# Dense layers of a two-block transformer: separate stages joined into two streams of weight units, with one norm taken into the stream

### What does this kernel compute?

```python
# end of block one
h = rmsnorm(x, norm_g[2]) * (1 + sc_f) + sh_f
u = causal_conv3(h @ ffn_up)                    # 1024 -> 2 x 2816
f = (silu(gate) * val) @ ffn_down               # 2816 -> 1024
x = x + g_f * rmsnorm(f, norm_g[3])
# block two: first feed forward, then the mixer's columns
h = rmsnorm(x, ffn1_norm)
x = x + 0.5 * (silu(h @ w_gate) * (h @ w_up)) @ w_down
h = rmsnorm(x, mix_norm); p = h @ w_in          # 12 tiles of 128 columns are "in_2a"
...
# after the mixer
x = x + y @ w_out
h = rmsnorm(x, ffn2_norm)
x = x + 0.5 * (silu(h @ w_gate) * (h @ w_up)) @ w_down
```

### Which lines change?

`Ring` takes the place of `Stream`: its units are those of several layers in a row, with the same 4 raw slots, 2 buffers and lead of 2 units, and `chain_stage` writes one block in which each layer (`ConvLayer`, `ProjectLayer`, `GluLayer`, `SumLayer`, `ColumnLayer`) says per unit what each engine does. All of it is written out unit by unit, without loops. The stages from `conv_up` to `in_2a` become one stage `dense` (with `ffn_n` in it), and `out2`, `ffn2_up`, `ffn2_down` become `ffn2`. Down layers have 24 units of 8, 8 and 6 tiles in place of 16 of 11. The first unit of a layer waits for its input: the down layers for the hidden tiles of each third, `in_2a` and `ffn2`'s up layer for `lo_made` tile by tile; the root's sum comes behind their first unit.

The norm ahead of the first gated layer (`AddAndScale`) now writes h = x times gain, without the root; its first two units are multiplied together, tile by tile as h is made, with a sum of squares behind each tile; the root comes after these products and is applied to the results (as `ffn2_up` did before).

```diff
+class Ring:
+    def load_others(self, sp):
+        for u in range(RAW, len(self.all)):
+            sp.wait_ge(self.split, u - RAW + 1)
+            self.load_unit(sp, u)
+    def round_hi(self, act, u):
+        kt = self.tiles(u)
+        act.wait_ge(self.loaded[u % RAW], self.landed[u])
+        if u >= PAIRS:
+            act.wait_ge(self.done, u - PAIRS + 1)
...
+def chain_stage(nc, old, name, layers, slots_of=None, load_next=None):
...
+            for u, (layer, v) in enumerate(ring.all):
+                pe.wait_ge(ring.split, u + 1)
+                layer.by_tensor(pe, v)
...
+            for u, (layer, v) in enumerate(ring.all):
+                if v == 0:
+                    layer.open_scalar(act)
+                if u + LEAD < units:
+                    ring.round_hi(act, u + LEAD)
+                layer.by_scalar(act, v)
...
+class AddAndScale:
+    def tensor(self, pe, layer):
+        pe.wait_ge(self.y_sums.added, KD)
+        pe.matmul(self.banks[:, 0], self.ones[:], self.y_sums.total[:], start=True, stop=True).then_inc(self.y_summed, 1)
+        keep_streaming(pe, layer.bank(2), UNTIL_SQUARES)
+        pe.wait_ge(self.ring.split, layer.first + 2)
+        for k in range(KD):
+            pe.wait_ge(self.lo_made, k + 1)
+            for v in range(2):
+                mm = three_products(pe, layer.bank(v), self.ring.weights(layer.first + v, k), layer.rhs(k), k == 0, k == KD - 1)
+                if k == KD - 1:
+                    mm.then_inc(self.ring.done, 1)
+            pe.wait_ge(self.squared, k + 1)
+            pe.matmul(self.banks[:, 1], self.ones[:], self.squares[:, k % 2], start=k == 0, stop=k == KD - 1)\
+              .then_inc(self.used, 1)
+    def scalar(self, act):
+        act.wait_ge(self.y_summed, 1)
+        self.root(act, self.banks[:, 0], self.y_rstd, self.y_rooted)
+        for k in range(KD):
+            act.wait_ge(self.added, k + 1)
+            act.activation(self.pair[0][:, k], self.x_t[:, k], ACT.Identity, scale=self.gain(k)).then_inc(self.hi_made, 1)
...
+            act.activation(self.squares[:, k % 2], self.x_t[:, k], ACT.Square).then_inc(self.squared, 1)
+    def scalar_root(self, act):
+        act.wait_ge(self.used, KD)
+        self.root(act, self.banks[:, 1], self.rstd, self.rooted)
...
+        layers = chain_stage(nc, old, "dense", [conv_up, conv_down, up, down, in_2a], load_next=lambda sp: load_2c(sp))
...
+            layers = chain_stage(nc, old, "ffn2", [out2, up, down], slots_of=gates)
```

More of the change, by code:

```diff
@@ L427, in sum @@
         pe.wait_ge(self.const, 2)
+        if self.squares is not None:
+            pe.wait_ge(self.squares.added, KD)
         pe.matmul(self.psum[:, 0], self.ones[:], self.total[:], start=True, stop=True).then_inc(self.summed, 1)
@@ new lines, with place, by_pool, constants @@
+class Layer:
+    def place(self, s):
+        pass
+    def by_pool(self, pool, v):
+        pass
+    def constants(self, dve):
+        pass
+    def open_scalar(self, act):
+        pass
+    def open_vector(self, dve):
+        pass
+    def wait_products(self, eng, v):
+        eng.wait_ge(self.ring.done, self.first + v + 1)
+    def multiply(self, pe, v, out, tiles, opens=True, closes=True, ready=None):
+        first, end = tiles
+        for k in range(first, end):
+            if ready is not None:
+                pe.wait_ge(ready, k + 1)
+            mm = three_products(pe, out, self.ring.weights(self.first + v, k - first), self.rhs(k),
+                                opens and k == first, closes and k == end - 1)
+        return mm
@@ L2338, in conv_hidden @@
+def chain_stage(nc, old, name, layers, slots_of=None, load_next=None):
+    with Stage(nc, name, old) as s:
+        ring = Ring(s, layers, None if slots_of is None else slots_of.raw)
+        yield ring.load_first if slots_of is None else lambda sp: ring.load_into_slots_of(slots_of, sp)
+        ring.place(s)
+        for layer in layers:
+            layer.place(s)
+        units = len(ring.all)
         block = s.block()
@@ L2348, in _ @@
         @block.scalar
         def _(act):
[L2350 to L2361, removed]
@@ L2377, in _ @@
-            rounds_ahead(dve, st.units, lambda u, j, r: st.split_lo(dve, u, j, r), convolve)
+            for layer in layers:
+                layer.constants(dve)
+            for u in range(LEAD):
+                ring.split_lo(dve, u)
+            for u, (layer, v) in enumerate(ring.all):
+                if v == 0:
+                    layer.open_vector(dve)
+                if u + LEAD < units:
+                    ring.split_lo(dve, u + LEAD)
+                layer.by_vector(dve, v)
         @block.gpsimd
@@ L2390, in _ @@
[L2390 to L2463, removed]
-                         between=None if roots is None else roots.wait)
-        @block.gpsimd
-        def _(pool):
-            pool.sem_inc(hidden_lo, 2)
-            def lower(t, b, r):
-                if roots is not None:
-                    pool.wait_ge(gated, t + 1)
-                    pool.tensor_tensor(gate[:, b], gate[:, b], roots.rstd[:], ALU.mult).then_inc(gate_scaled, 1)
-                pool.wait_ge(hidden_hi, t + 1)
-                pool.tensor_tensor(tile_of(hidden[1], t), product[:, b], tile_of(hidden[0], t).bitcast(F32),
-                                   ALU.subtract).then_inc(hidden_lo, 1)
-            rounds(pool, KF, 2, lower)
@@ L3302, in second_block @@
-        first_feed_forward(nc, old, A, x_t, cols["ffn1_norm_2"], h, y, y_gain, total, ends, open_mixer)
+        qa = mix_rstd = mix_tok = None
+        with Pair(nc, "ffn_hidden", KF) as hidden, nc.sbuf_tensor("dense_gate", [P, 2, T], F32) as gate, \
+                nc.sbuf_tensor("dense_mixed", [P, 2, 2, T], F32) as mixed, \
+                nc.sbuf_tensor("dense_product", [P, 2, T], F32) as product, \
+                nc.sbuf_tensor("dense_squares", [P, 2, T], F32) as squares, \
+                nc.sbuf_tensor("dense_ones", [P, P], F32) as ones, nc.sbuf_tensor("dense_eps", [P, 1], F32) as eps:
+            pass
```

477 lines of the change are left out of this document (365 added, 112 removed).

### Where does the old version spend its time?

The page is one execution under the profiler, slowest core; times in us unless marked ns, Lnnn a source line. Parts: engine busy times, 40 slices in busy tenths (PEclk is TensorE's granted clock), DMA queues, the critical chain, the costliest instruction groups (busy, mean ns, idle before and its releaser), DMA issues. The chain is left out here.

```text
span 2431.1 us, 30354 instructions
## 1 busy us (share of the span) xinstructions
PE 2276.7 (94%) x11006; PEld 1823.6 (75%) x11006; DVE 1069.7 (44%) x1987; ACT 925.5 (38%) x1387; POOL 371.3 (15%) x378
## 2 busy tenths in 40 slices
PE   5999987998999999899999999997899999999999
PEld 3678775784888778488878787864778877888787
DVE  6774545544454422422223333665663334333222
ACT  2234224445555422444322213323674424434311
POOL 0010432320222200011110002032340000222200
PEclk7999998998999999899999999998999999999999
DMA  8651301111333141233333234211203322333331
GB/s 285 232 152 35 118 21 31 62 36 35 103 95 95 52 143 48 69 95 95 96 108 96 64 78 117 61 35 42 70 19 92 98 82 83 95 95 96 105 95 58
DMA packets 350045, 211.91 MB, mean 87 GB/s; under 512 B 21708, under 2 KB 330114, under 8 KB 349917
## 3 DMA queue, kind: packets, MB, share of 16 engines
q1 hardware_dynamic: 348955, 209.84, 29.0%
q10 hardware_dynamic: 995, 0.82, 0.1%
HBM read 206.48 MB, written 9.24 MB: 89 GB/s over the span
## 5 line engine op out<-in xcount | busy, mean ns | idle before, releaser
L227 PE MATMUL ffn_up_psum<-h_hi,ffn_up_w_hi 128*128 128x512 f32 x704 | 274.4, 390 | 0.1
L229 PE MATMUL ffn_up_psum<-h_hi,ffn_up_w_lo 128*128 128x512 f32 x704 | 273.9, 389 | 0.0
L228 PE MATMUL ffn_up_psum<-h_lo,ffn_up_w_hi 128*128 128x512 f32 x704 | 273.9, 389 | 0.0
L331 DVE TENSOR_TENSOR ffn_up_w_lo<-ffn_up_raw,ffn_up_w_hi 128x1024 fp32r<-128x1024 f32 x88 | 107.7, 1225 | 325.4 <-ACT ffn_up_w_hi L327 325.4
L327 ACT ACTIVATE ffn_up_w_hi<-ffn_up_raw 128x1024 fp32r<-128x1024 f32 x88 | 93.1, 1060 | 164.6 <-PE ffn_up_psum L229 161.2
L227 PEld LDWEIGHTS ffn_up_psum<-h_hi,ffn_up_w_hi 128*128 128x128 f32 x704 | 132.1, 188 | 28.5 <-DVE ffn_up_w_lo L331 1.0
L229 PEld LDWEIGHTS ffn_up_psum<-h_hi,ffn_up_w_lo 128*128 128x128 f32 x704 | 132.1, 188 | 27.6
L228 PEld LDWEIGHTS ffn_up_psum<-h_lo,ffn_up_w_hi 128*128 128x128 f32 x704 | 132.1, 188 | 27.5 <-issue 0.2
L227 PE MATMUL ffn_down_psum<-ffn_hidden_hi,ffn_down_w_hi 128*128 128x512 f32 x352 | 137.9, 392 | 0.0
L228 PE MATMUL ffn_down_psum<-ffn_hidden_lo,ffn_down_w_hi 128*128 128x512 f32 x352 | 137.3, 390 | 0.0
L229 PE MATMUL ffn_down_psum<-ffn_hidden_hi,ffn_down_w_lo 128*128 128x512 f32 x352 | 137.2, 390 | 0.0
(11 more groups left out here) (671 smaller groups left out, 5331.0 us busy)
## 6 DMA issues: line engine op xcount, KB each, us to landing
conv_up_raw<-in_ffn_up_dram SPq DMA_DIRECT2D x44, 512.0 KB, 3.7
ffn_up_raw<-in_ffn_w_gate_dram SPq DMA_DIRECT2D x44, 512.0 KB, 3.7
ffn_up_raw<-in_ffn_w_up_dram SPq DMA_DIRECT2D x44, 512.0 KB, 3.7
ffn_down_raw<-in_ffn_w_down_dram SPq DMA_DIRECT2D x32, 704.0 KB, 4.4
late_slots<-in_ada_w_dram SPq DMA_DIRECT2D x16, 1024.0 KB, 6.0
branches_raw<-in_w_in_dram SPq DMA_DIRECT2D x24, 512.0 KB, 3.6
down_raw<-in_ffn_down_dram SPq DMA_DIRECT2D x16, 704.0 KB, 4.3
mod_slots<-in_ada_w_dram SPq DMA_DIRECT2D x4, 2048.0 KB, 20.6
```

The source lines that it names most:

```text
L227: pe.matmul(out, w_hi, r_hi, start=start, stop=False)
L228: pe.matmul(out, w_hi, r_lo, start=False, stop=False)
L229: return pe.matmul(out, w_lo, r_hi, start=False, stop=stop)
L331: dve.tensor_tensor(self.lo[:, j % PAIRS], self.raw[:, j], self.hi[:, j % PAIRS].bitcast(F32), ALU.subtract)\
```

### What were the times without the change?

| | us |
|---|---|
| median of 3 runs | 2435.7 |
| lowest, highest run | 2433.01, 2436.46 |
| profiled execution: span from first to last instruction | 2431.1 |
| TensorE busy in it | 2276.7 |
| mean granted clock of TensorE | 0.967 |

### What did the forecast say?

TensorE bounds the kernel, with 83.1 us lost at six layer borders. Gains there sum to 58.6 us: span 2431.1 to 2372.5, plus 4.6 to the median, 2377.1 us; 8 in 10 from 2368 to 2391.

### Did it help?

Run time went down by 2.5%.

The changed kernel takes 2373.57 us (median of 4 runs, 2373.04 to 2374.61), the kernel before on the same chip 2434.95 us (4 runs, 2433.01 to 2436.46): ratio 0.9745, 95% interval 0.9731 to 0.9759, 61.4 us faster. Forecast were 2377.0 us with 2368 to 2391. The profiled executions differ by 59.7 us (spans 2431.1 and 2371.4); the sum had 58.6.

The account below looks back on a forecast made before the run.

Parts of the forecast that it names:

- the sum: Both streams: gains of 14.0, 14.8, 6.8, 8.65, 7.1 and 7.3 us at six borders add to 58.6 us.
- Plain borders: Layer borders outside the norm: convolution, second and last up to down regain 14.0, 6.8 and 7.3 us, at cost 0.
- The cover that was named: Convolution up to down: TensorE has two units of 5.44 us while the late hidden tile needs 7.0 us.
- The root's sums: Down to mixer's columns and out to up: inline sums cost 2.3 and 1.0 us, so 8.65 and 7.1 gained.
- The norm: Ahead of the first gated layer: 21.2 us lost over four units where 36.0 were, gain 14.8 us.
- I take it to be low until E + 15.4: Norm: TensorE's clock stays low for 5.8 us of the tiles, in which 1.35 tiles are done.
- E: Norm: the end of the last down product, from which the prediction counts its times in us.
- rival 2: Norm's chain: table switches dearer than the rows show, a drain of 4 x 1.3 us, giving 2382 us; chance 0.05.
- Rival 1: Norm: TensorE stays at its lower clock throughout, eight tiles at 4.3 us, 13.7 us more, 2391 us; chance 0.12.
- Rivals 3 and 5: Borders keep part of their loss, 2388 us, chance 0.07; streams as slow as the stages, 2436, chance 0.02.
- Rival 4: Straight-line code feeds TensorE or ScalarE too slowly over 156 units; at 0.5 us each 2455 us; chance 0.04.
- From span to median: Whole kernel: the median lies 4.6 us above the profiled span and stays so, making 2372.5 into 2377.1 us.

### Why was the prediction right, and where it was off?

The direction and the size were right, and so was the mechanism at the plain borders. At the norm the gain came out by errors that cancel, which is luck. By its own steps:

- *Plain borders.* Right: three of five lose nothing. The cover that was named is real: where it is taken away, the convolution's border costs 9.7 us with loads ahead and 13.6 without, the gated one 6.6. The prediction put the cost without cover at "7.0 us" for the convolution, from the tail and one rounding; it left out the wall itself (a start of the next stage, the split, the half clock), and was 2.7 us short.
- *The root's sums.* Forecast 2.3 and 1.0 us, measured 1.9 and 1.0. The eight small ones took 0.95 us at full clock where the earlier trace rows have 1.71.
- *The norm.* Gain 14.8 us as forecast. The step that failed is "I take it to be low until E + 15.4": the low stretch was 3.4 us long, came at E + 2.9 and ended ahead of the first tile. It cost 0.9 us on y's sum, not 2.8 on tiles. Against that the first pair was ready at E + 10.9, not 9.6: 0.9 us of the clock and 0.4 us in VectorE's and ScalarE's turns. The third unit started at E + 30.25 (forecast 31.0). The fourth followed 6.99 us behind it, not 6.5: Silu's table load (1.28 us) lay on the path, where the prediction had it under VectorE's scaling (0.68). The fifth began at E + 42.8 (forecast 43.0). Tiles were 2.24 us apart, as said.
- *Table switches* (rival 2): no drain in any of the rows.
- *Rival 1*, low clock through the norm, did not come true; even without warm-ups only 5 us of a low stretch of 13.6 us lay on the tiles, and 2.4 us were lost, not 13.7. *Rivals 3 and 5* are out by the table of borders. *Rival 4*: in straight-line form the convolution's up layer keeps its step, 239.26 us from first to last product where the loop took 239.31, and the whole first stream, less the 23.1 us lost at its borders, comes to 0.2267 us a product (the second, less 1.0 us, to 0.2272, with a first product at half clock).
- *From span to median.* The prediction added 4.6 us, by the three runs before. Behind the change the median lies 2.2 us above the profiled span. This is 2.4 of the 3.4 us by which 2377.0 was too high; the other 1.1 are in the sum, 59.7 against 58.6: 0.4 more at the mixer's border and 1.2 of half-clock time beyond the borders' rows, less 0.6 outside the streams. The 4.6 held 2.7 us of spread between runs: the profiled run was the fastest of the kernel before (2433.01 us, 1.9 above its span).

### What carries over to other kernels?

A wall between two stages cost the last tile's whole tail here (2.8 or 5.7 us), then some 4 us until the pipeline was filled again, the end of it at half clock: read the tail behind the last product before you price it. In one stream that cost vanished where the next layer's first units covered the tail. What stays is order: each engine runs its program as written, and a rounding of weights that stands behind a root can leave TensorE without weights; moving it ahead was worth 1.5 us.

### What was not expected of the hardware?

An edit that shortens a path can move the half-clock stretch onto work that counts. Starting the tiles 1.7 us earlier gained nothing (21.15 against 21.2 us) since a second low stretch fell on them; three more warm-ups ahead of y's sum even lost 1.9 us; with three more behind it as well the stretch was gone and 1.0 us was won. In these kernels every low stretch in the norm began in idle time or within 0.7 us of its end, but not every idle time brought one. How the low level's place follows from the idle time stays open; that filling it cured the stretch is seen in one profile each of two kernels.
